# Attention on eight cores: GpSimd's weighted values, half products and bf16 copies moved to VectorE

## The edit

All weighted values are made by VectorE, the windowed multiplication is one instruction of VectorE over all 8 heads, and the bf16 copy of the compressed exponentials goes to VectorE, ahead of the three small steps that it already did at that place. The order of the steps and all buffers stay. GpSimd keeps the sums of the branches, the weight conversions by DMA and its work after the attention. Two signals each become one (e_vp for e_vpD and e_vpP, e_pm for e_pmD and e_pmP).

```diff
@@ pool
-            elif kind == "vp" and s[2] % 2 == 1:
-                j = s[2]
...
-                wv = wgb[:, j, :].rearrange("p (h o) -> p h o", o=1).broadcast_to([128, 8, 65])
-                e.tensor_tensor(VPs[j % 8], VF[:, j, :, :], wv, ALU.mult).then_inc(*e_vpP.up((g, j)))
-            elif kind == "pm":
...
-                    e.wait_ge(*e_ex.at(u))
...
-                    e.tensor_tensor(P3[:, 0:4, :], P3[:, 0:4, :], EBW[:, j - 2 * g + 4, 0:4, :], ALU.mult).then_inc(*e_pmP.up(u))
-            elif kind == "c_sum":
-                grp = s[2]
-                ncol = min(255, 16 * g + 15)
-                e.wait_ge(*k_ex.at((g, grp, 3)))
-                if (g, grp) != (SEQ[0], 0):
-                    e.wait_ge(*k_tr.at((g, 0) if grp else (earlier(g), 1)))
-                e.tensor_copy(ebf[:, :, 0:ncol], sb[:, :, 0:ncol]).then_inc(*k_bf.up((g, grp)))
@@ pe
-                if ph == "win":
-                    e.wait_ge(*e_pmP.at(u))
                 if ph == "win" or ph == "slc" and j >= 2 * g - 1:
-                    e.wait_ge(*e_pmD.at(u))
+                    e.wait_ge(*e_pm.at(u))
@@ dve
-            elif kind == "vp" and s[2] % 2 == 0:
+            elif kind == "vp":
                 j = s[2]
...
-                v.tensor_tensor(VPs[j % 8], VF[:, j, :, :], wv, ALU.mult).then_inc(*e_vpD.up((g, j)))
+                v.tensor_tensor(VPs[j % 8], VF[:, j, :, :], wv, ALU.mult).then_inc(*e_vp.up((g, j)))
             elif kind == "pm":
...
-                    v.tensor_tensor(P3[:, 4:8, :], P3[:, 4:8, :], EBW[:, j - 2 * g + 4, 4:8, :], ALU.mult).then_inc(*e_pmD.up(u))
+                    v.tensor_tensor(P3, P3, EBW[:, j - 2 * g + 4, :, :], ALU.mult).then_inc(*e_pm.up(u))
@@ dve
             elif kind == "c_sum":
                 grp = s[2]
                 v.wait_ge(*k_ex.at((g, grp, 3)))
+                if (g, grp) != (SEQ[0], 0):
+                    v.wait_ge(*k_tr.at((g, 0) if grp else (earlier(g), 1)))
+                v.tensor_copy(ebf[:, :, 0:ncol], sb[:, :, 0:ncol]).then_inc(*k_bf.up((g, grp)))
```

More of the change, by code:

```diff
@@ L539, in _program @@
     t_tbl, t_bao = sig("t_tbl"), sig("t_bao")
-    e_go, e_wg, e_vpD, e_pmD, e_fin = sig("e_go"), sig("e_wg"), sig("e_vpD"), sig("e_pmD"), sig("e_fin")
+    e_go, e_wg, e_vp, e_pm, e_fin, k_bf = sig("e_go"), sig("e_wg"), sig("e_vp"), sig("e_pm"), sig("e_fin"), sig("k_bf")
     k_acc, k_top, k_eT, k_on, k_pno, o_out = sig("k_acc"), sig("k_top"), sig("k_eT"), sig("k_on"), sig("k_pno"), sig("o_out")
     f_t, g_x1, g_hT, g_at, h_x1, h_o = sig("f_t"), sig("g_x1"), sig("g_hT"), sig("g_at"), sig("h_x1"), sig("h_o")
-    e_vpP, e_pmP, k_bf, e_onw, o_nb, f_mt, g_xn = (sig("e_vpP"), sig("e_pmP"), sig("k_bf"), sig("e_onw"), sig("o_nb"), sig("f_mt"),
-                                                   sig("g_xn"))
+    e_onw, o_nb, f_mt, g_xn = sig("e_onw"), sig("o_nb"), sig("f_mt"), sig("g_xn")
     def fm_out(stl, n):
@@ L552, in vp_done @@
     def vp_done(g, j):
-        return (e_vpD if j % 2 == 0 else e_vpP).at((g, j))
+        return e_vp.at((g, j))
     def scores(u):
@@ L635, in sp @@
         e.wait_ge(*e_qk.at((15, "fox", 31)))
-        e.wait_ge(*e_vpD.at((15, 30)))
-        e.wait_ge(*e_vpP.at((15, 31)))
+        e.wait_ge(*e_vp.at((15, 31)))
         for i in range(4):
@@ L776, in pool @@
                     e.dma_start(out=dv_, in_=sv_).then_inc(*conv[n % 4].up(n, 16))
-            elif kind == "vp" and s[2] % 2 == 1:
-                j = s[2]
[L779 to L783, removed]
-                wv = wgb[:, j, :].rearrange("p (h o) -> p h o", o=1).broadcast_to([128, 8, 65])
-                e.tensor_tensor(VPs[j % 8], VF[:, j, :, :], wv, ALU.mult).then_inc(*e_vpP.up((g, j)))
-            elif kind == "pm":
-                u = s[1:4]
-                _, ph, j = u
-                if ph == "win":
-                    P3 = Pts[place[u] % 9].rearrange("p (h t) -> p h t", h=8)
-                    e.wait_ge(*e_ex.at(u))
-                    if (g, j) == (SEQ[0], 2 * SEQ[0] - 4):
-                        e.wait_ge(*ld_eb.at(("w", 5)))
-                    e.tensor_tensor(P3[:, 0:4, :], P3[:, 0:4, :], EBW[:, j - 2 * g + 4, 0:4, :], ALU.mult).then_inc(*e_pmP.up(u))
-            elif kind == "c_sum":
-                grp = s[2]
-                ncol = min(255, 16 * g + 15)
-                e.wait_ge(*k_ex.at((g, grp, 3)))
-                if (g, grp) != (SEQ[0], 0):
-                    e.wait_ge(*k_tr.at((g, 0) if grp else (earlier(g), 1)))
-                e.tensor_copy(ebf[:, :, 0:ncol], sb[:, :, 0:ncol]).then_inc(*k_bf.up((g, grp)))
             elif kind == "sum" and s[2] == "win":
@@ L898, in act @@
                 if g != SEQ[0]:
-                    e.wait_ge(*e_vpD.at((earlier(g), 2 * earlier(g))))
-                    e.wait_ge(*e_vpP.at((earlier(g), 2 * earlier(g) + 1)))
+                    e.wait_ge(*e_vp.at((earlier(g), 2 * earlier(g) + 1)))
                 e.activation(wgb[:, 0:nj, :], wgt[:, 0:nj, :], AF.Exp).then_inc(*e_wx.up(g))
@@ L1470, in dve @@
                         v.wait_ge(*ld_eb.at(("w", 5)))
-                    v.tensor_tensor(P3[:, 4:8, :], P3[:, 4:8, :], EBW[:, j - 2 * g + 4, 4:8, :], ALU.mult).then_inc(*e_pmD.up(u))
+                    v.tensor_tensor(P3, P3, EBW[:, j - 2 * g + 4, :, :], ALU.mult).then_inc(*e_pm.up(u))
                 else:
                     v.wait_ge(*e_ex.at(u))
-                    v.tensor_tensor(P3, P3, EBS[:, j - 2 * g + 1, :, :], ALU.mult).then_inc(*e_pmD.up(u))
+                    v.tensor_tensor(P3, P3, EBS[:, j - 2 * g + 1, :, :], ALU.mult).then_inc(*e_pm.up(u))
             elif kind == "fin":
```

## What the kernel has to compute

```python
# FoX: scores carry the difference of the cumulated log forget gates
s = einsum('bhqd,bkhd->bhqk', qi, k) * SCALE
s = s + ci[..., None] - c[:, :, None, :]
o_fox = einsum('bhqk,bkhd->bqhd', masked_softmax(s, kpos <= qpos), v)

# NSA, compressed: its probabilities also rank the blocks that are selected
p_cmp = masked_softmax(s + bias, cmp_end <= qpos)
o_cmp = einsum('bgrqc,bgcd->bgrqd', p_cmp, vc)
imp = einsum('bgrqc,cs->bgqs', p_cmp, overlap)

# NSA, selected and windowed: scores with a bias by relative distance
p = masked_softmax(s + bias_win, wmask)
o_win = einsum('bgrqk,bgkd->bgrqd', p, vw)
```

## Where the time went without the edit

| what | before |
|---|---|
| median of 3 runs (range) | 1873.72 us (1863.76 to 1986.23) |
| profiled execution, time / span of the slowest core | 1869.46 us / 1867.9 us |
| busy in the span: PE, ACT, DVE, POOL | 1616.4, 976.0, 853.5, 463.1 us |
| busy in 430 to 1130 us (the attention): PE, ACT, DVE, POOL | 556.36, 587.71, 457.06, 335.17 us |
| granted TensorE clock in that stretch, share of full speed | 0.89 |
| idle time of PE in that stretch that DVE's results ended (9 lines) | 53 us |
| chain that ended last, share by engine: PE, ACT, DVE, POOL | 67%, 13%, 7%, 0% |
| score sums on DVE (L1516), x72 | mean 796 ns, in 400 to 800 us from 292 to 1310 ns |
| casts on POOL (L801), x32 | 20.3 us, mean 635 ns |

### Profiler output for the unedited kernel

How to read it: one execution, slowest core, us unless ns; L and a number is a source line. 1 busy time by engine, 2 the same in 40 slices (tenths; PEclk the granted TensorE clock), 3 DMA queues, 4 the chain that set the end, 5 groups by cost and what they waited for, 6 DMA issues and landing times.

```text
span 1867.9 us, 40936 instructions; the slowest of 8 cores (1846.1 to 1867.9 us)
## 1 busy us (share of the span) xinstructions
PE 1616.4 (87%) x14652; PEld 910.9 (49%) x14652; DVE 853.5 (46%) x1486; ACT 976.0 (52%) x1542; POOL 463.1 (25%) x456
## 2 busy tenths in 40 slices
PE   6889999678787888877787787999999999999897
PEld 4545655545454545554455454444444344344343
DVE  1334444367676857484847471232241350440422
ACT  3335544178888877988797886242241230330311
POOL 3100002054454535363636350222100000000000
PEclk9989999768899977999898888999999999999998
DMA  9942336753332222222222235410256265364343
GB/s 175 177 131 82 96 96 95 121 72 49 48 49 48 49 48 47 48 48 52 43 41 55 41 99 176 152 57 1 65 141 223 97 186 191 102 192 135 116 157 111
DMA packets 149031, 182.64 MB, mean 98 GB/s; under 512 B 59545, under 2 KB 115617, under 8 KB 147395
## 3 DMA queue, kind: packets, MB, share of 16 engines
q1 hardware_dynamic: 129940, 130.46, 23.4%
q0 software_dynamic: 18896, 49.56, 16.2%
HBM read 195.40 MB, written 50.89 MB: 132 GB/s over the span
## 4 chain that ended last, share of the span: by engine, by line
PE 67%; ACT 13%; issue 8%; DVE 7%; DMA 3%; SPq 1%; another core or an unknown queue 1%; DVEq 0%; ACTq 0%; POOL 0%; POOLq 0%
PE pair L996 65%; ACT arena L908 10%; ACT arena L921 2%; DVE arena L1462 1%; DMA out<-arena 1%; DMA arena<-xf 1%; DVE arena L1513 1%; DVE arena L1516 1%; PE pair L1005 1%; SPq L669 1%; PE pair L1203 1%; DMA arena<-ohc 1%; DVE arena L1474 0%; PE pair L1238 0%
## 5 line engine op out<-in xcount | busy, mean ns | idle before, releaser
L996 PE MATMUL pair<-arena 128*128 128x65 bf16 (+10 forms) x13936 | 1579.9, 276 | 213.4 <-ACT arena L908 86.5
L996 PEld LDWEIGHTS pair<-arena 128*128 128x128 bf16 (+2 forms) x13936 | 864.4, 102 | 901.6 <-issue 372.9
L908 ACT ACTIVATE arena<-pair 128x1024 bf16<-128x1024 f32 x634 | 618.3, 1032 | 124.5 <-PE pair L996 120.2
L942 ACT ACTIVATE arena<-pair 128x512 f32<-128x512 f32 x128 | 76.0, 597 | 312.1 <-PE pair L996 308.5
L785 POOL TENSOR_TENSOR arena<-arena 128x520 bf16<-128x520 bf16 x136 | 161.1, 1200 | 36.5 <-PE pair L996 36.1
L1628 DVE SCALAR_TENSOR_TENSOR arena<-pair,arena 128x512 bf16<-128x512 f32 x128 | 88.0, 690 | 118.5 <-ACT arena L942 118.3
L1462 DVE TENSOR_TENSOR arena<-arena 128x520 bf16<-128x520 bf16 x136 | 129.9, 967 | 8.3 <-PE pair L996 6.5
L794 POOL TENSOR_TENSOR arena<-arena 128x512 bf16<-128x512 bf16 x90 | 112.8, 1282 | 73.8 <-ACT arena L908 73.7
L1598 DVE TENSOR_TENSOR arena<-pair,arena 128x512 f32<-128x512 f32 x32 | 20.6, 685 | 199.8 <-PE pair L996 199.8
L815 POOL TENSOR_SCALAR arena<-arena 128x1024 bf16<-128x1024 f32 x16 | 17.9, 1117 | 301.7 <-ACT arena L961 301.7
L1471 DVE TENSOR_TENSOR arena<-arena 128x512 bf16<-128x512 bf16 x90 | 83.2, 957 | 13.3 <-ACT arena L908 12.6
(11 more groups left out here) (140 smaller groups left out, 902.7 us busy)
## 6 DMA issues: line engine op xcount, KB each, us to landing
arena<-wf_bf SPq DMA_DIRECT2D x256, 128.0 KB, 3.3
arena<-wf_bf SPq DMA_DIRECT2D x128, 256.0 KB, 3.9
arena<-xf SPq DMA_DIRECT2D x32, 512.0 KB, 4.9
wf_bf<-wf POOLq DMA_DIRECT2D x32, 512.0 KB, 9.2
arena<-xo SPq DMA_DIRECT2D x16, 512.0 KB, 4.9
out<-arena SPq DMA_DIRECT2D x16, 512.0 KB, 2.9
h_own<-arena POOLq DMA_DIRECT2D x8, 512.0 KB, 5.5
q_own<-arena POOLq DMA_DIRECT2D x8, 512.0 KB, 3.1
```

The lines of the kernel that those rows point to most:

```text
L908: e.activation(Pts[n % 9], scores(u)[:, :], AF.Exp, scale=SCALE).then_inc(*e_ex.up(u))
L942: e.activation(sqr[n % 2], bank(2 + ffc % 4)[:, 0:512], AF.Square).then_inc(*g_sq.up(n))
L996: return e.matmul(o, lhsT, rhs, start=first, stop=last, skip_group_check=True)
```

## Timing with the edit

Run time went down by 1.1%.

The kernel after takes 0.9886 of the time before, 95% interval 0.9845 to 0.9927: about 1% faster. The profiled execution took 1850.21 us (1869.46 before). Other executions of both kernels were lengthened by a lower clock on one die and are left out of the ratio; the plain medians of all runs (1879.8 and 1877.28 us) mix the two kinds and say nothing.

The account below looks back on a forecast made before the run. The prediction took the attention as bound by TensorE and ScalarE in turn (busy 556 and 588 of 700 us); 1873.7 - 20 us, rounded down a little, gave 1850 us, with 1822 to 1880 us in 8 of 10 cases.

Parts of the forecast that it names:

- VectorE does twice the values and whole products and is not busier: In the attention, VectorE takes over GpSimd's values, products and casts yet stays as busy as before, at 457 of 700 us.
- the values: Weighted values in the attention: 272 on VectorE at 0.69 us each, 188 us instead of 130, so +58 us.
- the products: Windowed products on VectorE: 90 whole ones at 0.68 us, 61 us instead of 83 for halves, so -22 us.
- the casts: Casts of the compressed exponentials, moved to VectorE: perhaps 16 us of added work.
- the score sums and small steps: VectorE's score sums and the small steps beside them in the attention lose some 60 us.
- the 53 us: TensorE's idle time between 430 and 1130 us that VectorE's results end; about 20 us expected back.
- Each step that TensorE waits for is shorter: VectorE's steps in the attention that TensorE waits for get shorter; largest single wait, a branch's last step, 15.2 us.
- GpSimd's 1.28 us: In the windowed branch, a product no longer waits for GpSimd's half, which takes 1.28 us.
- Nothing outside the attention moves: The parts ahead of and behind the attention were expected to gain nothing.
- those 20 us: The whole expected gain: about 20 us of TensorE's waits for VectorE in the attention, taken off 1873.7 us.
- The way to the slower side: VectorE's instructions don't shrink, its work exceeds 620 of 700 us, kernel about 1920 us; slower by over 2%: 0.07.

## Looking back

### Why the prediction was right, and what it left out

The kernel became 1% faster, 0.9886 of the time before (0.9845 to 0.9927), and the attention 15.5 us shorter, 767.5 to 752.0 us (mean of the 8 cores). The main cause: VectorE's instructions with two inputs from SBUF had been stretched by GpSimd's instructions that read SBUF, and with GpSimd's work gone TensorE waits less for VectorE, 27.6 us of its idle time instead of 48.1. With GpSimd repeating its old multiplications in buffers that nobody reads, the kernel after took 1.0342 of the time before (1.0306 to 1.0379), a value 922 ns instead of 733, a product 1158 ns instead of 693; with memsets of about the same length in their place a product took 682 ns and the kernel 0.9931 (0.9905 to 0.9958). So it is the reading beside VectorE that costs. With the work moved and GpSimd reading on, the attention took 834.0 us, 66.5 more than before; without the reading it took 82.0 us less than that. That anything waited for GpSimd's own results is not seen: in the attention of the kernel before GpSimd ended no idle time of TensorE, ScalarE or VectorE on any core.

The Trainium skill, page "SBUF — State Buffer", section "Who interferes with whom", says that a VectorE instruction with two SBUF inputs contends with a GpSimd instruction that reads SBUF and not with one that only writes it. The two runs agree: 1158 ns and 682 ns for the same product.

Point by point:

- VectorE does twice the values and whole products and is not busier: right. The forecast was -8 us of busy time in 700 us of the attention; measured were 457.06 and 441.52 us on the slowest core of each profile. The terms came out as well: in the attention, mean of the cores, the values added 55 us (forecast 58), the products took away 25 (22), the casts added 14 (16), and the score sums and small steps lost 60 (60).
- TensorE gets about 20 of the 53 us back that VectorE's results end: right in size. As a mean of all cores the 48.1 us fell by 20.5.
- Each step that TensorE waits for is shorter: right only in part. The largest single wait, for the last step of a branch, gave 1.1 of the 20.5 us (14.7 to 13.6 us; the step reads PSUM and took 691 and 690 ns). The copy of the merged branches from PSUM took 678 and 683 ns, and the wait for it fell from 7.4 to 1.9 us. Such steps became no shorter, so a shorter wait for them fits that VectorE came to them sooner.
- A windowed product no longer waits for GpSimd's 1.28 us: this brought nothing that the trace shows, since TensorE never waited for GpSimd there; the windowed branches went from 133.4 to 131.7 us.
- Nothing outside the attention moves: right; the parts ahead and behind changed by 1.8 and 0.1 us.
- The gain is those 20 us: here a term was missing. Waits of TensorE that nothing in the trace ends grew from 5.5 to 15.9 us. They come with the weight conversions that GpSimd starts by DMA: with all conversions issued during the projections, they were 0.3 us in both kernels, and the change made the attention 20.3 us shorter (753.5 to 733.2 us). The waits for ScalarE grew as well, from 84.8 to 87.8 us. Against this, TensorE's busy time in the branches fell from 588.4 to 584.0 us, and the first FoX branch and the part ahead of the attention gave 3.0 and 1.8 us. That these offset most of the missing term, so that the end lay near the forecast, is luck, and so is the profiled execution's 1850.21 us beside the forecast 1850.
- The casts were booked as 16 us of load, with no gain of their own. They cost VectorE 14.2 us and gave 10.8 us of the attention: with the products moved it took 755.2 us, with products and casts 744.4 us, since the compressed steps beside the cast were less stretched (a scaling 861 to 459 ns) and the selected branches fell from 293.0 to 283.8 us.
- The values were booked as 58 us of load that the end of the stretching pays for. Moved alone they gave 0.9955 of the time (0.9938 to 0.9972), but on top of the rest their share is negative here: with products and casts alone the attention took 744.4 us and the kernel 0.9877 of the time (0.9856 to 0.9897), with the whole change the attention took 752.0 us. The two ratios don't differ beyond their intervals; the mean span of the cores does, 1829.5 to 1833.4 us in four executions against 1836.2 and 1837.9 us in two. Moving the values as well cut the waits for VectorE from 35.1 to 27.6 us, and raised the waits without a releaser from 2.6 to 15.9 us.
- The way to the slower side, VectorE's work growing at stretched times, did not come since the stretching ended; with it put back the kernel was 3.4% slower than before.

The conversions start at other moments because GpSimd's list is nearly empty: on core 1 of the kernel before they stood behind the values of the block and started at 807.31 us, 13 us ahead of the last scaling of the FoX branch (820.38 us); after, they started at 797.00 us, right behind GpSimd's sum, 31 us ahead of it (828.44 us). In the run with memsets, where the old waits stood in front of them again, waits without a releaser still made 7.2 us, so the moment isn't all. That TensorE lacks instructions in these stops, which come by DMA as well, is borne out by the times: in the traces of all runs, 31 stops of more than 1 us in the attention each ended 1.2 to 1.7 us after a 16 KB transfer of the profile's instruction queue, and each of these transfers ran among those of the conversions. How the conversions delay them is open. What moving the values is worth with the conversions out of the way was not run.

### What to carry to other kernels

Before work is shared between GpSimd and VectorE, compare the median of VectorE's lines with their minimum: where two inputs come from SBUF and GpSimd reads beside them, half the work can take longer than the whole (957 ns for half a product, 693 ns for a whole one). An engine that is emptied reaches its DMA issues earlier, so look at what else these transfers meet. And try the parts of such a change by themselves: here the products and casts alone, without the values, carried all the gain (0.9877 of the time, the whole change 0.9886).

### What the runs showed of the hardware

- GpSimd's multiplications into buffers that nobody reads lengthened the attention from 752.0 to 834.0 us although no engine waited for them.
- The Trainium skill, page "SBUF — State Buffer", section "Who interferes with whom", says that a VectorE instruction with at most one SBUF input, outside the two-port modes, doesn't contend with GpSimd. For a copy of 128x1024 bf16 from PSUM to SBUF (676 to 692 ns before) the run with memsets agrees where only a memset ran beside it: 49 copies of the 8 cores took 680 to 685 ns. It differs where GpSimd also issued a weight conversion by DMA just ahead of the memset: 16 of 19 such copies took 1589 to 2248 ns and ended some 50 ns after the memset. Why is open. The copies of the slowest core, minimum, median and maximum in ns:

```profile
L1565 DVE COPY arena<-pair x16: 681/684/2152, 444.9 to 1147.7; 128x1024 bf16<-128x1024 bf16 x16
```

- TensorE stood still for 4.2 us inside a group of transposes without a wait, and for up to 6 us elsewhere, while weight conversions filled the DMA engines (busy share 1.15 and 1.06 in the two stretches of 5 us up to and into a stop of 6 us); with the conversions out of the attention such stops made 0.3 us. All 31 stops of more than 1 us ended 1.2 to 1.7 us after a 16 KB transfer of the profile's instruction queue.
